# Gated-linear heads: the query product of a level ahead of the arguments of the next level

## The diff under test

In every head and at every level, the query product of level u is now issued ahead of the arguments of level u+1, and at level 0 the low part of the first weight slab is formed between the two. Before, this was the order of level 0 of the first head alone. The arguments, products and reads are the same ones.

```diff
         def hg_dve(dve, m, h, slabs):
-            first = isinstance(m, int) and m == 0
-            if not first:
-                split_lo_dve(dve, *slabs[0])
             for u in range(LEVELS):
-                if not (first and u == 0):
-                    hg_arguments(dve, m, u + 1)
                 hg_operands(dve, m, u)
-                if first and u == 0:
+                if u == 0:
                     split_lo_dve(dve, *slabs[0])
-                    hg_arguments(dve, m, u + 1)
+                hg_arguments(dve, m, u + 1)
                 hg_score_read(dve, m, u)
                 if u in (2, 5):
                     split_lo_dve(dve, *slabs[1 + (2, 5).index(u)])
```

## The computation

```python
b = jnp.cumsum(gc, axis=1)
diff = b[:, :, None] - b[:, None, :]
dec = jnp.where(tri, jnp.exp(jnp.where(tri, diff, 0.0)), 0.0)
a = jnp.einsum('bthk,bshk,btshk->bhts', qc, kc, dec)
o = jnp.einsum('bhts,bshv->bthv', a, vc) + jnp.einsum('bthk,bhkv->bthv', qc * jnp.exp(b), s)
```

## The kernel as it stood

| | before |
|---|---|
| time, median of 3 | 1883.32 us (1881.76 to 1885.1) |
| profiled execution: time | 1881.8 us |
| profiled execution: span | 1880.0 us |
| TensorE busy | 1846.6 us (98%) |
| VectorE busy | 1341.9 us (71%) |
| ScalarE busy | 706.7 us (38%) |
| TensorE waited for `hg_qlev` | 1.4 us, once |
| granted TensorE clock, mean | 0.995 |

### One profiled run, no edit

One profiled execution on the slowest core, in us unless ns is written; L12 is line 12 of the kernel. 1 busy time (PEld: TensorE's weight loads), 2 busy tenths in 40 slices (PEclk: granted clock), 3 DMA queues, 4 the chain that ended last, 5 costly groups with the idle time before them and its releaser, 6 DMA issues.

```text
span 1880.0 us, 32350 instructions
## 1 busy us (share of the span) xinstructions
PE 1846.6 (98%) x12632; PEld 1828.5 (97%) x12632; DVE 1341.9 (71%) x2119; ACT 706.7 (38%) x1081; POOL 416.7 (22%) x222
## 2 busy tenths in 40 slices
PE   6999999999999999999999999999999999999997
PEld 6999999999999999999999999999999999999997
DVE  7778999885698888888854444654648778826854
ACT  3224442442376666666542224000124144403421
POOL 0450010005200000000043333555552600050032
PEclk8999999999999999999999999999999999999999
DMA  8343225221221111112142221333322422221312
GB/s 323 105 134 124 90 99 194 86 83 61 78 75 53 56 44 61 51 58 73 62 150 87 88 71 61 125 124 134 124 68 68 157 101 87 83 88 60 123 46 68
DMA packets 50456, 179.74 MB, mean 96 GB/s; under 512 B 6960, under 2 KB 11696, under 8 KB 45872
## 3 DMA queue, kind: packets, MB, share of 16 engines
q1 hardware_dynamic: 43920, 168.94, 25.9%
q10 hardware_dynamic: 6432, 9.36, 1.6%
HBM read 170.94 MB, written 4.72 MB: 93 GB/s over the span
## 4 chain that ended last, share of the span: by engine, by line
PE 90%; DVE 4%; ACT 3%; DMA 1%; issue 1%; SPq 1%; ACTq 0%; POOL 0%; DVEq 0%; POOLq 0%
PE acc L402 56%; PE acc L1131 12%; PE mix L1131 9%; PE mix L1783 4%; PE acc L435 3%; DMA ada_head<-ada_dram 1%; ACT x_norm L1335 1%; PE mix L1815 1%; PE mix L2102 1%; PE mix L1802 1%; PE mix L2086 1%; PE mix L1810 0%; PE mix L2097 0%; PE mix L619 0%; PE mix L2110 0%
## 5 line engine op out<-in xcount | busy, mean ns | idle before, releaser
L376 POOL TENSOR_SCALAR w_hi<-raw 128x1024 fp32r<-128x1024 f32 x109 | 133.4, 1224 | 1430.1 <-PE acc L402 813.0
L402 PE MATMUL acc<-h_hi,w_hi 128*128 128x320 f32 x1664 | 394.1, 318 | 9.2 <-DVE h_lo L677 7.0
L402 PE MATMUL acc<-h_hi,w_lo 128*128 128x320 f32 x1664 | 381.8, 310 | 0.0
L402 PE MATMUL acc<-h_lo,w_hi 128*128 128x320 f32 x1664 | 381.5, 310 | 0.0
L402 PEld LDWEIGHTS acc<-h_hi,w_hi 128*128 128x128 f32 x1664 | 277.2, 190 | 13.5 <-issue 7.8
L378 POOL TENSOR_TENSOR w_lo<-raw,w_hi 128x1024 fp32r<-128x1024 f32 x109 | 284.4, 2609 | 9.1
L402 PEld LDWEIGHTS acc<-h_hi,w_lo 128*128 128x128 f32 x1664 | 281.1, 189 | 0.0
L402 PEld LDWEIGHTS acc<-h_lo,w_hi 128*128 128x128 f32 x1664 | 280.8, 189 | 0.0
L402 PE MATMUL acc<-u_hi,w_hi 128*128 128x320 f32 x704 | 164.0, 310 | 3.0 <-DVE u_lo L1212 1.2
L402 PE MATMUL acc<-u_hi,w_lo 128*128 128x320 f32 x704 | 163.4, 310 | 0.0
L402 PE MATMUL acc<-u_lo,w_hi 128*128 128x320 f32 x704 | 163.4, 310 | 0.0
(11 more groups left out here) (307 smaller groups left out, 3630.0 us busy)
## 6 DMA issues: line engine op xcount, KB each, us to landing
raw<-w_dram SPq DMA_DIRECT2D x176, 512.0 KB, 3.9
pair_raw<-wp_dram SPq DMA_DIRECT2D x32, 1024.0 KB, 4.8
ada_raw<-ada_dram SPq DMA_DIRECT2D x56, 512.0 KB, 4.4
ada_head<-ada_pe_dram SPq DMA_DIRECT2D x8, 512.0 KB, 14.9
ada_head<-ada_dram SPq DMA_DIRECT2D x8, 512.0 KB, 15.0
x<-x_dram SPq DMA_DIRECT2D x2, 1280.0 KB, 13.4
ret_swap<-pre ACTq DMA_DIRECT2D x32, 80.0 KB, 2.6
y_dram<-x SPq DMA_DIRECT2D x16, 160.0 KB, 1.8
```

The lines of the kernel that those rows point to most:

```text
L376: pool.tensor_scalar(w_hi[:, slot, :], raw[:, slot, :], 1.0, 1.0, ALU.mult, ALU.mult).then_inc(hi_done, 1)
L402: last = pe.matmul(acc[g][:, b, 0:HT], w[:, s, k * P:(k + 1) * P], tile[:, b * HT:(b + 1) * HT], start=(k == 0 and n == 0), stop=(k == k_t ...
```

## Timing with the edit

The kernel now needs 0.77% more time.

The changed kernel takes 1897.88 us (median), against 1882.92 us for the kernel before; the ratio is 1.0077 with a 95% interval of 1.0064 to 1.0091. It is slower by 15 us. One of the four executions after, of 5948.2 us at a granted clock of 0.302, is left out of the ratio, and without it the median is 1897.70 us. The profiled execution took 1898.07 us, its span 1896.3 us against 1880.0 us.

A forecast was written before the change was run, and what follows sets the result against it. TensorE, busy 55.00 of 55.00 us in the second head, was taken to bound the kernel. Waits of 1.8 us in seven heads and 3 us in the first, about 15 us, gave 1898 us, between 1889 and 1906.

The forecast's parts named there:

- TensorE bounds the stretch and has no idle time to give back: Second head: TensorE is busy 55.00 of 55.00 us, so a changed VectorE order can hardly help and delay is not regained.
- A level becomes a serial chain of arguments, exponentials and product: VectorE's levels: arguments 1.69, exponentials 1.37, hand-overs 0.1, product 0.74, about 3.9 us; about 4.3 us with a weight split.
- The product of level 6 ends 1.5 us after TensorE's need: Second head's last score unit: product ends at about 618.1 us, unit had begun at 616.6, so TensorE waits about 1.5 us.
- Some 0.3 us more for the last two products: End of each head: some 0.3 us more TensorE wait, making 1.8 us per head with the 1.5 us.
- Perhaps 3 us in the first head: First head: TensorE loses perhaps 3 us, since the products start late there.
- The sum itself, 7 x 1.8 + 3: Whole kernel: seven heads at 1.8 us and the first at 3 us lose about 15 us.
- the exponentials at the levels: VectorE's levels: only one score read (0.79 us) separates arguments and product, while ScalarE's pair of exponentials needs 1.37 us.
- the split of the first slab: Second head's start: split follows level 0's product, ahead of four levels of 3.9 us and two of 4.3 us.

## Review

### Why the prediction came out as it did

The main cause of the measured 15 us: VectorE's chain in a head became longer than TensorE's slack, so that TensorE waits in every head for the query product of level 6, the operand of the head's last score unit (unit 7, counted from 0). With the new order everywhere that product ended 27.08 us after the head's first score unit, and TensorE would have used it at 25.58 us. Two parts make the chain longer, and it takes both: the new order at level 0 alone gave 1884.59 us, the new order at the later levels alone 1882.67 us, and both together 1897.88 us, against 1882.8 us before. That the exponentials' time in the chain matters, and not VectorE's order as such, was shown with that order left as it is: when ScalarE formed the exponential for the query product before that of the keys, the kernel took 1881.74 us.

The prediction was 1898 us, by a wait of TensorE of about 1.8 us per head and 3 us in the first. Point by point:

- TensorE bounds the stretch and has no idle time to give back. It holds: a stretch of 55 us had 55.00 us of matmuls before and has 53.86 us now, and the waits add up over the heads. The Trainium skill, "Perfetto Trace Analysis", section "Optimization Strategy", tells its readers to look for gaps on the engine that they optimize and for the semaphore that each waits on. Before the change this engine had no gaps here, and that was the sign that only a loss could come.
- A level becomes a serial chain of arguments, exponentials and product, about 3.9 us against 3.1 us, and about 4.3 us with a weight split. Measured: 3.87, 3.12 and 4.28 us; the 3.12 us are those of a run that kept the old order from level 1 on. The order before left the arguments of the following level between a level's own arguments and its product, and ScalarE worked meanwhile.
- The product of level 6 ends 1.5 us after TensorE's need. Measured: 27.08 - 25.58 = 1.50 us. That it fits to the digit is luck: counted from the head's first unit (590.79 us before), the forecast had the product end at 618.1 - 590.79 = 27.31 us and the need at 616.6 - 590.79 = 25.81 us, both 0.23 us too late. The loss up to the start of unit 7 is a little larger, 27.21 - 25.58 = 1.63 us, since TensorE takes 0.13 us to start on the product.
- Some 0.3 us more for the last two products, 1.8 us per head. Measured over six heads: 1.89 us, so 0.39 us more than the 1.50 us. From unit 7 to the key transposes it is 0.10 us (3.89 instead of 3.79 us), and from there to the next head's first unit 0.19 us (22.60 instead of 22.41 us).
- Perhaps 3 us in the first head. This is the term that was mis-sized: 2.31 us (55.75 instead of 53.44 us from its first unit to that of the second head). The first head already had a wait of 1.38 us for the product of level 0, of which 0.17 us was left afterwards, since that product now comes sooner. The 3 us had no working, so which part of them was too large stays open. The sum itself, 7 x 1.8 + 3, is 15.6 us, which the prediction took as about 15.
- The description of the change ahead of the prediction took the first head's old order from the code: product, then split. The trace of before shows split, arguments, product there as well (starts at 538.97, 540.11 and 541.72 us), because its head index is a register and the condition was never met.
- The prediction did not split the 1.5 us into its two parts. It named the exponentials at the levels as the mechanism and counted the split of the first slab as one term of the sum. The runs show that the exposed exponentials alone, with the old start of the chain, fit into the slack with 0.9 us to spare (25.58 - 24.70 = 0.88). With the 1.13 us of that split put back ahead of the first product the kernel took 1889.13 us, 8.75 us less than with the whole change.

The sum checks: from the first unit of head 1 to that of head 8 it is 916.21 - 538.13 = 378.08 us instead of 901.77 - 537.35 = 364.42 us, 13.66 us more. The profiled spans differ by 16.3 us. Of the remainder 0.78 us lie ahead of head 1's first unit (538.13 instead of 537.35 us), which the change does not touch, and 1.42 us in the last head up to its key transposes (30.80 instead of 29.38 us). The medians differ by 15.0 us.

### What to carry to other kernels

When an engine issues in order and hands a result to another engine and takes it back, put work of the next step between the two; taking the result back "as early as possible" puts the partner's whole latency into the chain. Price such a change by the time at which the last consumer needs the chain's result, not by busy shares: here two changes that cost 0 and 2 us alone cost 15 us together, since both drew on the same slack of about 1.6 us. If a chain is short of slack, look first at the order inside the partner: exchanging two independent exponentials gave back all that VectorE's order had lost (1881.74 us against 1882.8 us before, a difference within the noise).

### What the runs showed of the hardware

The short waits did not lower TensorE's clock: with waits of up to 1.12 us in every head the granted clock stayed at 1.00 in these stretches, its upper level of 2.4 GHz.

An exponential over 640 columns held ScalarE for 0.72 to 0.74 us, and the pair's starts lay 0.62 to 0.65 us apart. The logarithm of the gates, over 640 columns as well but with a bias operand, took 0.81 to 0.84 us. By the Trainium skill, "ScalarE: Activation LUTs", section "Rules for kernel authors" (about 0.3 us for an instruction whose bias is a pointer operand, and 0.83 ns per element), the one with the bias operand would take an estimated 0.83 us, and the trace agrees.

Ten score matmuls that started on a fresh product took 1.35 to 1.38 us instead of 1.28 us, and a head lost 1.89 us where 1.12 us were recorded as a wait. So a part of what a late operand costs shows here as busy time and not as a wait.
